# Attention units in a pipeline between dense matmuls: transposes one step later, samples in pairs, another order

## The edit

Transposes move from two steps behind the scores to three, the product with the values from three to four; a fourth buffer of exponentials holds what that keeps alive. Even cores' sample units take two samples at once. VectorE does a step's maxima ahead of the sums, and multiplies two of the four heads of a memory unit, GpSimd the other two. Layer 1's order mixes memory, sample and band units, its memory queries are projected earlier, and an even core's layer 0 has a step every 56 matmuls; an odd core's layer 1 one every 14 instead of 16.

```diff
     def attend(self):
-        if t >= n + 3 or (t < n and us[t]["gate"] not in self.opened):
+        if t >= n + 4 or (t < n and us[t]["gate"] not in self.opened):
...
-        s, r, q, v = at(t), at(t - 1), at(t - 2), at(t - 3)
+        s, r, q, v = at(t), at(t - 1), at(t - 3), at(t - 4)
...
-    samp = [dict(kind="smem", l=0, s=s, gate="x0") for s in range(core.ns)]
+    two = [list(range(s, min(s + 2, core.ns))) for s in range(0, core.ns, 2)]
+    samp = [dict(kind="smem", l=0, ss=ss, gate="x0") for ss in two]
     order = []
-    for i in range(max(len(blocks), len(samp))):
-        order += samp[i:i + 1] + blocks[i:i + 1]
...
-    p.load_feed(order, 50)
+    for i in range(len(blocks)):
+        order += blocks[i:i + 1] + (samp[i // 2:i // 2 + 1] if i % 2 else [])
...
+    p.load_feed(order, 56)
...
-    order = [band(0, jp, i) for jp in range(2) for i in range(8)]
+    order = [band(0, 0, i) for i in range(8)]
     for i in range(8):
-        order += xs[i:i + 1] + xb[i:i + 1]
+        order += (xs[i // 2:i // 2 + 1] if i % 2 == 0 else []) + [xb[i], band(0, 1, i)]
     order += [band(0, 2, i) for i in range(8)] + sg[0]
     half = len(order)
     order += [band(1, jp, i) for i in range(8) for jp in range(3)] + sg[1]
...
-    for c in (0, 1):
+    for c in (0, 1, 12, 13):
         l1_q(c)
-    p.load_feed(order, 12 if even else 16)
-    for c in (2, 3, 12, 13, 14, 15, 4, 5, 6, 7, 8, 9, 10, 11):
+    p.load_feed(order, 12 if even else 14)
+    for c in (14, 15, 2, 3, 4, 5, 6, 7, 8, 9, 10, 11):
         l1_q(c)
...
-        Er = [view("RC", 15360 + 2048 * i, (4, 256)) for i in range(3)]
+        Er = [view("RC", 15360 - low + 2048 * i, (4, 256)) for i in range(4)]
...
             def exps(n):
-                if n >= 3:
-                    q.wait_ge(("T", n - 3))
+                if n >= 4:
+                    q.wait_ge(("T", n - 4))
...
                 elif u["kind"] == "smem":
-                    i = copy(E[:, 0, :], bk(("S", n))[:, 0:256], AF.Exp, bias=s_[:, 0:1], scale=1.0, accum_out=s_[:, 4:5])
+                    for j in range(len(u["ss"])):
+                        i = copy(E[:, j, :], bk(("S", n))[:, 256 * j:256 * j + 256], AF.Exp, bias=s_[:, j:j + 1], scale=1.0, accum_out=s_[:, 4 + j:5 + j])
...
             def sums(n):
                 elif u["kind"] == "mem":
                     q.wait_ge(("out", ("S", n)))
                     done(e.reciprocal(out=s_[:, 16:20], in_=s_[:, 4:8]), "dve_stat", ("rcp", n))
+                    q.wait_ge(("rcp", n))
+                    for h in range(2):
+                        i = e.tensor_scalar(out=Er[n % 4][:, h, :], in0=Er[n % 4][:, h, :], scalar1=s_[:, 16 + h:17 + h], scalar2=None, op0=ALU.mult)
+                    done(i, "dve_p", ("Pd", n))
...
                 elif kind == "att":
                     _, sc, sm, tr, _ = s
+                    if sc is not None:
+                        maxes(sc)
                     if sm is not None:
                         sums(sm)
-                    if sc is not None:
-                        maxes(sc)
                     if tr is not None:
                         turned(tr)
...
                     elif u["kind"] == "mem":
-                        rows = [E[:, hd, :] for hd in range(4)]
+                        rows = [None, None, E[:, 2, :], E[:, 3, :]]
```

More of the change, by code:

```diff
@@ L168, in until @@
     def until(self, k):
-        while self.t < min(k + 4, len(self.feed) + 3):
+        while self.t < min(k + 5, len(self.feed) + 4):
             assert self.attend()
@@ L275, in make_plan @@
     blocks = [dict(kind="mem", l=0, t0=core.halo + 128 * i, gate="x0") for i in range(core.nk)]
-    samp = [dict(kind="smem", l=0, s=s, gate="x0") for s in range(core.ns)]
+    two = [list(range(s, min(s + 2, core.ns))) for s in range(0, core.ns, 2)]
+    samp = [dict(kind="smem", l=0, ss=ss, gate="x0") for ss in two]
     order = []
-    for i in range(max(len(blocks), len(samp))):
-        order += samp[i:i + 1] + blocks[i:i + 1]
-    for s in range(2, core.ns):
-        samp[s]["pre"] = [("k", order.index(samp[s - 2]) + 1), ("v", order.index(samp[s - 2]) + 4)]
-    p.load_feed(order, 50)
-    for u in samp[0:2]:
+    for i in range(len(blocks)):
+        order += blocks[i:i + 1] + (samp[i // 2:i // 2 + 1] if i % 2 else [])
+    for k in range(1, len(samp)):
+        samp[k]["pre"] = [("k", order.index(samp[k - 1]) + 1), ("v", order.index(samp[k - 1]) + 5)]
+    p.load_feed(order, 56)
+    for u in samp[0:1]:
         for what in "kv":
@@ L377, in make_plan @@
     xb = [dict(kind="mem", l=1, t0=core.main + 128 * i, gate="q15") for i in range(8)]
-    xs = [dict(kind="smem", l=1, s=s, gate="q15") for s in range(core.ns)]
+    xs = [dict(kind="smem", l=1, ss=ss, gate="q15") for ss in two]
     band = lambda gp, jp, i: dict(kind="self", i=i, gp=gp, jp=jp, gate="q%d" % (6 * gp + 2 * jp + 1))
-    sg = [[dict(kind="sself", s=s, gp=gp, gate="q%d" % (5, 11)[gp]) for s in range(core.ns)] for gp in range(2)]
-    order = [band(0, jp, i) for jp in range(2) for i in range(8)]
+    sg = [[dict(kind="sself", ss=ss, gp=gp, gate="q%d" % (5, 11)[gp]) for ss in two] for gp in range(2)]
+    order = [band(0, 0, i) for i in range(8)]
     for i in range(8):
-        order += xs[i:i + 1] + xb[i:i + 1]
+        order += (xs[i // 2:i // 2 + 1] if i % 2 == 0 else []) + [xb[i], band(0, 1, i)]
     order += [band(0, 2, i) for i in range(8)] + sg[0]
@@ L387, in make_plan @@
     if even:
[L388 to L392, removed]
-    for c in (0, 1):
+        xs[0]["pre"] = [("k", order.index(xs[0]) - 4), ("v", order.index(xs[0]) - 3)]
+        for k in range(1, len(xs)):
+            xs[k]["pre"] = [("k", order.index(xs[k - 1]) + 1), ("v", order.index(xs[k - 1]) + 5)]
+        sg[0][0]["pre"] = [("kv", order.index(xs[-1]) + 5)]
+    for c in (0, 1, 12, 13):
         l1_q(c)
-    p.load_feed(order, 12 if even else 16)
-    for c in (2, 3, 12, 13, 14, 15, 4, 5, 6, 7, 8, 9, 10, 11):
+    p.load_feed(order, 12 if even else 14)
+    for c in (14, 15, 2, 3, 4, 5, 6, 7, 8, 9, 10, 11):
         l1_q(c)
@@ L548, in program @@
         SLOTS = slots_of(core)
+        TW = (max(b - a for a, b in TA + TB + T1) + 7) // 8 * 8
+        low = 256 if even else 0
         off, raw = arena, {}
-        for n, size in (("RX", 64 * tok), ("RA", 32 * tok), ("RB", 32 * tok), ("RC", 29696 if even else 27648), ("RS", 4096 * core.slots), ("RN", 5824),
+        for n, size in (("RX", 64 * tok), ("RA", 32 * tok), ("RB", 32 * tok), ("RC", 31488 if even else 27648), ("RS", 4096 * core.slots), ("RN", 12 * TW + 1024),
                         ("RK", 4096 if even else 2240)):
@@ L570, in program @@
         RING = [view("RA", 0, (8, tok)), view("RB", 0, (8, tok))]
-        sq = [view("RN", 800 * i, (400,)) for i in range(2)]
+        sq = [view("RN", 2 * TW * i, (TW,)) for i in range(2)]
         SQ = {"m": sq, "f": sq + [view("RC", 15360 + 800 * i, (400,)) for i in range(4)], "x": sq + [view("RC", 800 * i, (400,)) for i in range(4)]}
[L573 to L579, removed]
-        Er = [view("RC", 15360 + 2048 * i, (4, 256)) for i in range(3)]
-        Es = [view("RC", 15360 + 2048 * i, (4, 128)) for i in range(3)]
-        PTr = [view("RC", 21504 + 2048 * i, (1024,)) for i in range(2)]
+        rr = [view("RN", 4 * TW + 4 * TW * i, (TW,), F32) for i in range(2)]
+        rmem = view("RN", 12 * TW, (256,), F32)
+        CUX = view("RC", 0, (4 + SAMP + 10 * NS,), F32)
+        Yb = [view("RC", 4864 - low + 1600 * i, (400,), F32) for i in range(2)]
+        Cb = [view("RC", 8064 - low + 1600 * i, (400,), F32) for i in range(2)]
+        mkT = view("RC", 11264 - low, (4, 256))
+        mv = view("RC", 13312 - low, (2, 512))
+        Er = [view("RC", 15360 - low + 2048 * i, (4, 256)) for i in range(4)]
+        Es = [view("RC", 15360 - low + 2048 * i, (4, 128)) for i in range(4)]
+        PTr = [view("RC", 23552 - low + 2048 * i, (1024,)) for i in range(2)]
         memT = view("RB", 8 * tok, (16, 256), F32)
@@ L598, in program @@
             sqs = view("RC", 8960, (NS, 2, 64))
-            sKT = view("RC", 25600, (NS, 2, 128))
+            sKT = view("RC", 27392, (NS, 2, 128))
             sVc = view("RK", 0, (NS, 256))
-            smk = [view("RC", 25600, (4, 256)), view("RK", 2048, (4, 256))]
-            smv = [view("RC", 27648, (2, 512)), view("RN", 1600, (2, 512))]
+            smk = [view("RC", 27392, (4, 256)), view("RK", 2048, (4, 256))]
+            smv = [view("RC", 29440, (2, 512)), view("RN", 4 * TW, (2, 512))]
             sT = view("RK", 0, (12, 16), F32)
             sst = CUX[:, 2 + SAMP:2 + SAMP + 10 * NS].rearrange("p (s k) -> p s k", s=NS)
-            Ys = [view("RC", 4864 + 1600 * i + 4 * (nprl[2] + 2), (10 * NS,), F32).rearrange("p (s k) -> p s k", s=NS)[:, :, 0:8] for i in range(2)]
+            Ys = [view("RC", 4864 - low + 1600 * i + 4 * (nprl[2] + 2), (10 * NS,), F32).rearrange("p (s k) -> p s k", s=NS)[:, :, 0:8] for i in range(2)]
```

(144 more changed lines are left out.)

12 lines of the change are left out of this document (7 added, 5 removed).

## The computation

```python
def cross_attention(qm, mk, mv):
    s = jnp.einsum('nqhd,nmhd->nhqm', q, mk).astype(jnp.float32) * (MEM_HEAD_DIM ** -0.5)
    p = jax.nn.softmax(s, axis=-1).astype(mv.dtype)
    o = jnp.einsum('nhqm,nmhd->nqhd', p, mv)

def band_attention(q, kk, vv, sinks, key_valid):
    s = jnp.einsum('nqkgd,njkd->nkgqj', qg, kk).astype(jnp.float32) * (HEAD_DIM ** -0.5)
    s = jnp.where(mask, s, -jnp.inf)
    m = jnp.maximum(jnp.max(s, axis=-1, keepdims=True), sink)
    e = jnp.exp(s - m)
    p = e / (jnp.sum(e, axis=-1, keepdims=True) + jnp.exp(sink - m))
    o = jnp.einsum('nkgqj,njkd->nqkgd', p.astype(vv.dtype), vv)
```

## The kernel as it stood

| | us |
|---|---|
| median of three runs (2992.62 to 2994.47) | 2994.4 |
| the profiled execution | 2995.33 |
| its span, core 2, the slowest | 2993.6 |
| core 3, an odd one | 2921.3 |
| core 2, share of the span busy: TensorE, VectorE, ScalarE, GpSimd | 95%, 33%, 16%, 14% |
| mean granted clock of core 2, of core 3 | 0.982, 0.991 |

### One profiled run, no edit

The page is one execution under the profiler, slowest core; times in us unless marked ns, Lnnn a source line. Parts: engine busy times, 40 slices in busy tenths (PEclk is TensorE's granted clock), DMA queues, the critical chain, the costliest instruction groups (busy, mean ns, idle before and its releaser), DMA issues.

```text
span 2993.6 us, 49482 instructions; the slowest of 8 cores (2921.3 to 2993.6 us)
## 1 busy us (share of the span) xinstructions
PE 2852.3 (95%) x18852; PEld 1786.5 (60%) x18852; DVE 975.8 (33%) x2115; ACT 479.0 (16%) x1420; POOL 426.3 (14%) x754
## 2 busy tenths in 40 slices
PE   4999999999999999999998787899999999999997
PEld 1556666666666666666664444566666666666664
DVE  1324435341302113131245457664121121312216
ACT  2212202100010000000223333330000001000013
POOL 0013311000000100001004555500001000000000
PEclk8999999999999999999999998999999999999999
DMA  8465457344272643416133432624425334162513
GB/s 193 82 110 89 77 69 128 59 78 91 56 129 49 127 71 65 77 29 113 22 65 52 75 51 32 107 50 80 76 43 100 70 74 77 25 122 43 99 29 120
DMA packets 80860, 232.44 MB, mean 78 GB/s; under 512 B 11680, under 2 KB 26592, under 8 KB 80608
## 3 DMA queue, kind: packets, MB, share of 16 engines
q0 software_dynamic: 60624, 204.79, 39.8%
q1 hardware_dynamic: 20000, 24.41, 2.8%
HBM read 424.80 MB, written 11.11 MB: 146 GB/s over the span
## 4 chain that ended last, share of the span: by engine, by line
PE 90%; DVE 3%; issue 2%; DMA 2%; ACT 1%; POOL 1%; SPq 1%; DVEq 0%; ACTq 0%; POOLq 0%
PE bank L669 87%; DMA sbe_rx<-xe 1%; PE bank L789 1%; ACT sbe_rc L859 1%; POOL sbe_rc L1292 1%; DVE sb_st L1046 1%; DVE bank L1042 1%; DVE sb_st L1025 0%; DVE sbe_rx L1025 0%; SPq L1305 0%; PE bank L733 0%; SPq L1312 0%; DVE sbe_rx L1028 0%; ACT sbe_rn L859 0%; DVE sbe_rc L1025 0%
## 5 line engine op out<-in xcount | busy, mean ns | idle before, releaser
L669 PE MATMUL bank<-sbe_ra,sbe_rs 128*128 128x364 bf16 (+2 forms) x5840 | 974.1, 318 | 8.6 <-ACT sbe_ra L859 5.9
L669 PE MATMUL bank<-sbe_rb,sbe_rs 128*128 128x364 bf16 (+1 forms) x4608 | 775.4, 322 | 4.8 <-DMA sbe_rs<-attn_w_in 4.3
L669 PEld LDWEIGHTS bank<-sbe_ra,sbe_rs 128*128 128x128 bf16 x5840 | 569.6, 98 | 341.8 <-issue 25.8
L669 PEld LDWEIGHTS bank<-sbe_rb,sbe_rs 128*128 128x128 bf16 x4608 | 454.0, 99 | 273.3 <-issue 19.5
L1025 DVE TENSOR_TENSOR sbe_rx<-sbe_rx,bank 128x364 f32<-128x364 f32 (+1 forms) x768 | 407.2, 531 | 421.5 <-PE bank L669 413.1
L859 ACT ACTIVATE sbe_rc<-bank 128x364 f32<-128x364 f32 (+5 forms) x332 | 154.1, 466 | 1863.4 <-PE bank L669 1863.4
L669 PE MATMUL bank<-sbe_rb,sbe_rc 128*128 128x364 bf16 (+2 forms) x2048 | 362.2, 318 | 0.0
L669 PE MATMUL bank<-sbe_ra,sbe_rc 128*128 128x364 bf16 (+2 forms) x1888 | 342.5, 317 | 0.0
L1025 DVE TENSOR_TENSOR sbe_rb<-sbe_rc,bank 128x364 bf16<-128x364 f32 (+2 forms) x180 | 90.2, 507 | 576.7 <-PE bank L669 570.1
L669 PEld LDWEIGHTS bank<-sbe_rb,sbe_rc 128*128 128x128 bf16 x2048 | 200.2, 98 | 116.0 <-issue 0.4
L1025 DVE TENSOR_TENSOR sbe_ra<-sbe_rc,bank 128x364 bf16<-128x364 f32 x132 | 70.2, 532 | 578.3 <-PE bank L669 578.3
(11 more groups left out here) (135 smaller groups left out, 1307.8 us busy)
## 6 DMA issues: line engine op xcount, KB each, us to landing
sbe_rs<-w_down POOLq DMA_DIRECT2D x55, 512.0 KB, 5.8
sbe_rs<-w_gate POOLq DMA_DIRECT2D x46, 512.0 KB, 7.2
sbe_rs<-w_up POOLq DMA_DIRECT2D x41, 512.0 KB, 8.0
sbe_rs<-conv_w_in POOLq DMA_DIRECT2D x37, 512.0 KB, 9.1
sbe_rc<-w_gate POOLq DMA_DIRECT2D x28, 512.0 KB, 8.5
sbe_rc<-w_up POOLq DMA_DIRECT2D x28, 512.0 KB, 7.3
sbe_rc<-w_down POOLq DMA_DIRECT2D x22, 512.0 KB, 6.4
sbe_rs<-w_out_a POOLq DMA_DIRECT2D x32, 320.0 KB, 4.2
```

The lines of the kernel that those rows point to most:

```text
L669: i = e.matmul(out, lhsT=lhs(k), rhs=rhs(k), start=k == 0, stop=k == n - 1)
```

## Measured

Change in run time: -1.5%.

The changed kernel takes 2947.8 us (median), against 2994.1 us for the kernel before: a ratio of 0.9847, 95% interval 0.983 to 0.9865, or some 46 us less. The profiled execution after took 2945.7 us, the one before 2995.33 us.

What follows compares the result with a forecast made beforehand. The even cores, with TensorE on core 2, were taken to set the end, odd cores at 2921 us bounding the win. 33 us of waits and 12 us of clock gave 2994 - 45 = 2949 us, 8 times in 10 between 2920 and 2980.

Steps and rivals of the forecast that it cites:

- The sum: Whole kernel, set by core 2's TensorE: 33 us less waiting and 12 us from the clock, 2994 - 45 = 2949 us.
- Two steps don't cover the chain; three should: Layer 1 band units: merge, maximum, exponentials and GpSimd's 2.4 us of multiplies before transposes outlast two TensorE steps, not three.
- some 3 us: The length taken for one step on TensorE in layer 1's attention.
- About two thirds of the waits: Core 2, layer 1 attention: of TensorE's three largest waits, 49.5 us in sum, 33 us would go.
- Maxima ahead of the sums keep VectorE from standing still: VectorE in attention steps: maxima first stops it standing for ScalarE with an eviction behind it; no size of its own.
- The rival: Reciprocals behind the next unit's merge and maximum: 48 x 1.39 / 3 = 22 us added, 3016 us; slower given 0.05.
- Halving the memory weights' GpSimd work acts on the 18.5 us: Memory units: less multiplying on GpSimd shortens TensorE's largest transpose wait, 18.5 us; no separate gain given.
- Pairing takes away steps, not matmuls: Sample units taken in pairs: fewer steps with the same matmuls; no size given.
- The clock: Layer 1 query projections, 363 against 322 ns a matmul: 18 us put down to lower clock after pauses, 12 us won back.
- gain a little themselves: Odd cores, ending at 2921 us, would gain a little and bound the win.

## Review

### Why the prediction was right, and where its reasons were not

**The main cause: two of the changes, which need each other.** The transposes one step later, together with the maxima ahead of the sums, give 33 of the 46 us: put into the kernel before by themselves they take it from 2994 to 2961 us. The later step alone takes it to 2974 to 2976 us. Maxima first without the later step was not tried in the old order; in the new one it makes the kernel slower than before, 3036.7 us. Pairs and order give the rest: with them, and without the split of the memory weights, the kernel takes 2945.1 us.

**The sum held.** I forecast 33 us less waiting and 12 us from a higher clock, 2949 us. From the norm ahead of layer 1's attention to the norm behind it, TensorE's idle time fell by 29.2 us (71.3 to 42.2) and its busy time for the same 2823 matmuls by 15.8 us (387.7 to 371.8). The measured time was 2947.8 us.

**"Two steps don't cover the chain; three should": right for GpSimd.** TensorE's waits for GpSimd fell from 31.3 to 1.2 us. In the kernel before with the later step alone there are none. The step was not the only way: order, pairs and split with two steps and sums first left 11.7 us. And the "some 3 us" that I gave a step was too short for the kernel before, whose band units follow each other at 3.98 us or more.

**"About two thirds of the waits": right in sum, by luck in its parts.** I took two thirds of TensorE's three largest waits, 49.5 us. In fact the two for GpSimd went almost to nothing and the one for VectorE stayed, 18.2 to 16.3 us; all waits for VectorE together even rose, from 25.6 to 31.7 us. The size came out because I had left VectorE a part of the waits, not because I knew which.

**"Maxima ahead of the sums keep VectorE from standing still": right, but only half of why it pays.** I thought of evictions stuck behind a waiting VectorE. VectorE's standing for ScalarE's last exponential is indeed gone (19.2 us before, 19.5 us with the sums put first again in the changed kernel, none after). But putting the sums first again costs 23 us (2970.6 us), and of that TensorE's waits for VectorE are 6.9 us, its waits for ScalarE as much, and 9.4 us are longer busy time at a lower clock (0.94 instead of 0.96). The traces show a ring: with sums first, VectorE waits for ScalarE's exponentials of one unit before it does the maxima of the next, which ScalarE's next exponentials need. No two band units start less than 3.98 us apart in any of the four kernels with sums first, the one before among them. With maxima first the first eight start 3.1 us apart on average; in the last third the gain is small, 3.89 against 4.05 us. What part of the 23 us is the ring and what part the evictions was not separated.

**The rival was real.** I named reciprocals standing behind the next unit's maxima as the way to a slower kernel, at 3016 us. With the added step taken out of the changed kernel just that happens: GpSimd starts late, TensorE waits for it 80.7 us in all, and the kernel takes 3036.7 us. So the order on VectorE loses 60 us with two steps (3036.7 against 2976.7 us) and wins 23 us with three (2947.8 against 2970.6 us). I had treated these as two separate helps.

**"Halving the memory weights' GpSimd work acts on the 18.5 us": wrong.** With all of it back on GpSimd the kernel takes 2945.1 us, not to be told from 2947.8 us.

**"Pairing takes away steps, not matmuls", with no term for pairs and order: mis-sized.** Pairs, order and the split gave 17 us where neither the later step nor maxima first was there (2976.7 us), and pairs and order 14 to 16 us on top of these two (14 us of core 2's stretch, 424.5 to 410.7 us). Which of pairs, the order of units, the earlier memory queries and the new distances between steps it is was not tried.

**The clock.** I had taken two thirds of 18 us for it; TensorE's busy time for the same matmuls fell by 15.8 us. In pieces of 50 us of the kernel before, the granted clock was lowest where TensorE waited most, but not always: two rows of core 2 (window, length, busy us of TensorE first, granted clock third from the end).

```profile
1800.00:1850.00 50.00, 36.55 (x259) 19.96 (x260) 35.41 (x101) 18.92 (x105) 27.07 (x53) 0.83 0.18 28
1850.00:1900.00 50.00, 41.53 (x323) 22.49 (x322) 42.33 (x118) 22.99 (x123) 35.22 (x62) 1.00 0.36 60
```

Over the whole stretch the mean went from 0.93 to 0.96, and to 0.88 in the kernel with the added step taken out. The engine's two levels are 1.2 and 2.4 GHz, and a mean between is time at each. The Trainium skill, in "TensorE: Matmul & The Clock Gate", the part on the HAM clock gate, says that the gate goes by how busy TensorE has been; the trace agrees with the direction (0.96 at 42.2 us idle, 0.93 at 71.3 us, 0.88 at 88.6 us).

**The odd cores bounded nothing in the end.** They finish at 2914 to 2924 us, some 20 us ahead of the even ones. That they "gain a little themselves" did not come true for the whole change: the later step and maxima first by themselves took them from 2921 to 2927 us to 2897 to 2908 us, and the rest of the change, with a step every 14 matmuls instead of 16 in their layer 1, took most of that back.

### What to carry to other kernels

When units flow through several in-order engines, look for the ring: an engine that waits for the end of one unit before it starts what the next unit needs. It shows as one fixed interval between starts (3.98 us here), and more distance between the stages doesn't break it; the order inside the engine's step does. Reordering moves the delay to another engine, though, so try the order and the distance together: here the order alone loses 60 us, with one more step it wins 23 us.

### What the runs showed of the hardware that I had not expected

A multiply of 128x256 bf16 by a column of scalars took 394 ns (median) on VectorE, with a spread from 286 to 503 ns; on GpSimd one of that size took 916 ns (mean) before the change. The first row is from the tile view of VectorE in the changed kernel, 1600 to 1770 us (minimum, median, maximum), the second from the groups of the kernel before, 1590 to 2050 us (busy, mean ns, idle before):

```profile
L1103 DVE TENSOR_SCALAR sbe_rc<-sbe_rc,sb_st x16: 286/394/503, 1646.7 to 1711.0; 128x256 bf16<-128x256 bf16 x16
```

```profile
L1292 POOL TENSOR_SCALAR sbe_rc<-sbe_rc,sb_st 128x256 bf16<-128x256 bf16 x40 | 36.3, 916 | 25.7 <-DVE sb_st L1078 25.3
```

VectorE was faster by more than two, and the split still gained nothing: of the 37.4 us that TensorE's waits still make in the changed kernel, 31.7 us are for VectorE and 1.2 us for GpSimd.
